# Modulation sums of the dilated stage: from GpSimd to VectorE, behind the product beside them

### What does this kernel compute?

```python
def dilated_mixer(h, w_in, w_out, cos, sin):
    q, k, v, z = jnp.split(h @ w_in, [G * E, 2 * G * E, 2 * G * E + E], axis=-1)
    q = apply_rope(q.reshape(B, S, G, H, Dh), cos, sin)
    k = apply_rope(k.reshape(B, S, G, H, Dh), cos, sin)
    for g in range(G):
        r = DIL_RATES[g]
        o, lse = banded_attention(...)
        ...
    wts = jax.nn.softmax(jnp.stack(lses, axis=0), axis=0)
    o = jnp.sum(wts[..., None] * jnp.stack(outs, axis=0), axis=0)
    return (o.reshape(B, S, E) * jax.nn.silu(z)) @ w_out

# second network
cond = jax.nn.silu(c)
mod = cond @ ada_w[i] + ada_b[i]
sh_m, sc_m, gt_m, sh_f, sc_f, gt_f = jnp.split(mod[:, None, :], 6, axis=-1)
```

### Which lines change?

`mod_line` names VectorE for the 48 modulation blocks of this stage, the call of `sum_block` goes from GpSimd's program to VectorE's, and in VectorE's program it stands behind both halves of product j and its slots, before `take_mod` of the block before. The function called is the same.

```diff
     if m < N_SETUP:
         return ("pe", "dve", "pe", "pool", "pe")[m % 5]
-    return "dve" if m < N_SETUP + N_CONV else "pool"
+    return "dve"
...
                             dve_rope(e, N_G * hd + (j - 2) // 2, j % 2, h)
                         slot(hd, 4 * j + 2 * h + 1)
                     if j >= 2:
+                        sum_block(e, dve_mod, N_SETUP + N_CONV + 6 * hd + j - 2)
                         if before is not None:
                             take_mod(e, before)
                         before = N_SETUP + N_CONV + 6 * hd + j - 2
...
                     for i in range(4):
                         slot(hd, 4 * j + i)
-                    if j >= 2:
-                        sum_block(e, pool_mod, N_SETUP + N_CONV + 6 * hd + j - 2)
```

### What does the profiler show before the change?

The page is one execution under the profiler, slowest core; times in us unless marked ns, Lnnn a source line. Parts: engine busy times, 40 slices in busy tenths (PEclk is TensorE's granted clock), DMA queues, the critical chain, the costliest instruction groups (busy, mean ns, idle before and its releaser), DMA issues.

```text
span 3481.5 us, 37918 instructions
## 1 busy us (share of the span) xinstructions
PE 3062.3 (88%) x14153; PEld 2441.1 (70%) x14153; DVE 1699.9 (49%) x3071; ACT 1269.1 (36%) x2344; POOL 1071.6 (31%) x730
## 2 busy tenths in 40 slices
PE   5999998897797979788778887899789999999997
PEld 5777776776675757567567655566577788888886
DVE  3544445346464464645444517999933432323224
ACT  2311114344444444444453435665342421212122
POOL 2222223433333334233351223322003332323231
PEclk7999999998998989899889998999999999999998
DMA  6232231311121111112121210000002111111111
GB/s 171 61 97 65 81 87 47 124 50 48 49 55 43 49 49 49 49 49 55 43 73 49 72 52 19 1 1 1 1 1 92 42 46 52 44 53 42 56 40 64
DMA packets 313328, 184.56 MB, mean 53 GB/s; under 512 B 9086, under 2 KB 308026, under 8 KB 312890
## 3 DMA queue, kind: packets, MB, share of 16 engines
q1 hardware_dynamic: 313146, 182.12, 18.3%
HBM read 169.50 MB, written 12.60 MB: 52 GB/s over the span
## 4 chain that ended last, share of the span: by engine, by line
PE 53%; DVE 19%; issue 12%; ACT 7%; POOL 5%; DMA 3%; SPq 0%; DVEq 0%; ACTq 0%; POOLq 0%
PE psum L586 44%; DVE work L1439 2%; DVE top L1437 2%; POOL w_lo L564 1%; ACT d_prob L1692 1%; DVE d_prob L1268 1%; DVE rot L1232 1%; DMA w_raw<-in_conv_w_in 1%; PE psum L767 1%; PE psum L946 1%; ACT w_hi L555 1%; ACT swp L1790 1%; PE psum L927 1%; DVE l_g L1290 1%; DVE d_prob L1258 1%
## 5 line engine op out<-in xcount | busy, mean ns | idle before, releaser
L586 PE MATMUL psum<-h_hi,w_hi 128*128 128x512 f32 x2576 | 1066.4, 414 | 82.5 <-ACT swp L1790 36.9
L586 PE MATMUL psum<-h_hi,w_lo 128*128 128x512 f32 x2576 | 1021.3, 396 | 0.0
L586 PE MATMUL psum<-h_lo,w_hi 128*128 128x512 f32 x2576 | 1021.3, 396 | 0.0
L564 POOL TENSOR_TENSOR w_lo<-w_raw,w_hi 128x1024 fp32r<-128x1024 f32 (+4 forms) x221 | 490.1, 2218 | 1548.9 <-ACT w_hi L555 1533.6
L586 PEld LDWEIGHTS psum<-h_hi,w_hi 128*128 128x128 f32 x2576 | 496.9, 193 | 203.3 <-issue 54.8
L586 PEld LDWEIGHTS psum<-h_hi,w_lo 128*128 128x128 f32 x2576 | 494.2, 192 | 108.7
L586 PEld LDWEIGHTS psum<-h_lo,w_hi 128*128 128x128 f32 x2576 | 497.2, 193 | 103.5 <-issue 6.0
L555 ACT ACTIVATE w_hi<-w_raw 128x1024 fp32r<-128x1024 f32 (+4 forms) x221 | 209.4, 948 | 521.6 <-DMA w_raw<-in_conv_w_in 245.4
L1127 DVE SCALAR_TENSOR_TENSOR x<-psum,mod,x 128x512 f32<-128x512 f32 x128 | 95.9, 751 | 305.5 <-PE psum L586 305.4
L1789 ACT ACTIVATE swp<-psum 64x512 f32<-64x512 f32 x96 | 57.0, 594 | 352.5 <-DVE rot L1232 352.5
L1437 DVE MAX8 top<-work 128x8 f32<-128x384 f32 (+5 forms) x192 | 171.2, 892 | 3.3
(11 more groups left out here) (219 smaller groups left out, 4533.8 us busy)
## 6 DMA issues: line engine op xcount, KB each, us to landing
w_raw<-in_dil_w_in SPq DMA_DIRECT2D x64, 512.0 KB, 4.4
w_raw<-in_ada_w SPq DMA_DIRECT2D x48, 512.0 KB, 5.7
w_raw<-in_f_w_in SPq DMA_DIRECT2D x44, 512.0 KB, 3.9
w_raw<-in_conv_w_in SPq DMA_DIRECT2D x32, 512.0 KB, 4.4
w_raw<-in_w_mod SPq DMA_DIRECT2D x32, 512.0 KB, 5.5
w_own<-in_w_mod SPq DMA_DIRECT2D x16, 512.0 KB, 7.6
x_park<-x SPq DMA_DIRECT2D x2, 4096.0 KB, 12.5
x<-x_park SPq DMA_DIRECT2D x16, 512.0 KB, 3.7
```

The source lines that it names most:

```text
L564: e.tensor_tensor(w_lo[:, s % SPLIT, 0:kt, :], w_raw[:, n % RAW, 0:kt, :], hi, ALU.subtract).then_inc(*pool_lo.up("w", s))
L586: mm = e.matmul(to, wp[:, s % SPLIT, k, :], ap[:, k, halves[h]], start=first, stop=end)
```

### How long did it take before?

| | before |
|---|---|
| median of 3 runs | 3479.36 us (3479.15 to 3484.31) |
| profiled execution: its time / span | 3483.33 us / 3481.5 us |
| PE busy | 3062.3 us (88%) |
| DVE busy | 1699.9 us (49%) |
| ACT busy | 1269.1 us (36%) |
| POOL busy | 1071.6 us (31%) |
| dilated heads, 700 to 1800 us: busy PE / DVE / POOL | about 74 to 95% / 44 to 66% / 32 to 44% per 100 us |

### What was predicted before the run?

In the dilated heads neither engine is full; a loop of small waits sets the pace. Delay 6 less relief 2.7, 3.3 us, 40 times, 130 us, less some 20 of slack: about 110 us more, 3590 us (3530 to 3660, eight times in ten).

### What happened to the run time?

Run time went up by 5.1%.

| | before | after |
|---|---|---|
| median of 3 runs | 3479.36 us | 3661.48 us (3658.96 to 3662.58) |
| ratio | | 1.0512, 95% interval 1.0491 to 1.0533 |
| span of the profiled execution | 3481.5 us | 3660.8 us |
| PE / DVE / ACT / POOL busy | 3062.3 / 1699.9 / 1269.1 / 1071.6 us | 3120.2 / 1739.7 / 1269.3 / 832.5 us |
| ScalarE's wait for loads of the dilated weights | 22.7 us in 13 places | 289.8 us in 36 places |

The time rose by 182.1 us. The stretch that rows 2 and 3 show lies in the fifth head, not in the fourth as it is called ahead. From the first step of that head's combination to the same step of the next head it took 153 us before (1234 to 1387 us) and 174 us after (1325 to 1499 us).

The account below looks back on a forecast made before the run.

Parts of the forecast that it names:

- late loads: Dilated heads, behind products 2 to 6: weight load waits for VectorE's later sum, high part begins 6 us later, 40 times.
- VectorE's relief: VectorE's pairs of small multiplies: 3.30 us while GpSimd summed, 0.62 us otherwise; some 2.7 us come back per place.
- slack: At the products' ends in the dilated heads: may hide some 20 us of the 130 us net delay.
- the work of the sums: Sums moved from GpSimd to VectorE, dilated heads: 3.2 us each, 154 us for 48; in the forecast, part of the load's delay.
- The strongest way to the other side: Dilated heads: VectorE runs far enough ahead of ScalarE to hide the later load; only relief stays, 3440 us; faster given 0.06.

Follow-up runs that it names:

- two earlier runs: Kernel after with loads in order w, w, m, m: whole sum at the product's end 3573.44 us; sums cut to their last add 3433.60 us.

### Why the forecast direction held and the size did not

The forecast was 3590 us (3530 to 3660); measured were 3661.48 us, 182 us more than before in place of 111. That is 1.5 us beyond the range, less than the three runs differ among themselves (3658.96 to 3662.58 us). The main cause is the place of VectorE's sums, at the end of the product. With the same sums on the same engine half a product earlier, and nothing else changed, the kernel took 3498.62 us: 163 of the 182 us are the place.

Two costs meet there, each about half of the price. A weight room is given back late, so that ScalarE stands waiting for a load (289.8 us in place of 22.7 us); with only the order of the loads changed this wait was gone and the time fell by 88 us. And the work falls on a stretch in which other engines wait for VectorE and GpSimd disturbs it; with all but the last add of each sum left out, and the rooms still late, the time fell by 94 us.

**The sum of the forecast against the runs.** The forecast added 240 us for the late loads, took off 108 us for VectorE's relief and 20 us for slack, and put the work of the sums at nothing beyond the delay that it causes. The kernel with neither the work nor the late rooms took 3433.60 us; late rooms alone cost 134.0 us more than that, the work alone 139.8 us, and both together 227.9 us, 46 us less than the two prices added. The kernel with neither lies 45.8 us under the kernel before, because GpSimd's sums are gone (25.6 us) and the loads come in the new order (21.7 us); 227.9 less 45.8 is the measured 182. So the delay was put too high, the relief too high, and the work too low. These errors partly cancel, and that the forecast came within 71 us is in part luck.

**The late load: mechanism right, price not.** The forecast said that the load of the weights two products on would start behind VectorE's sum, and the high part 6 us later, in 40 places, 240 us in all. ScalarE's wait for these loads rose by 267 us, 36 waits of 8.05 us, so the wait was sized well. But a us of waiting was not a us of time: taking the wait away by the order of the loads gave back 88 us, and 205.7 us of such waits alone cost 134.0 us. One reason why so little came back is shown: with the load in time, GpSimd's low part mostly falls on VectorE's sum (on 30 of 44 of its multiplies, 8 of 45 before the cure), and a sum takes 4.07 us in place of 2.99 us.

**The work of the sums: the step that failed.** The forecast counted the sum's 3.2 us (2.99 us measured) only as a part of the delay of the load. It has a price of its own: with the loads in time and the sum at the end of the product the kernel took 3573.44 us, 139.8 us above the one without work and lateness. ScalarE's wait for VectorE's rotations rose with it, from 292.3 to 394.1 us. Between the halves of the product, with the loads in time, the sum takes 2.74 us and fills VectorE's wait for TensorE (87.7 us left of 166.6 us), and the kernel took 3482.26 us, 49 us above. How the 91 us between these two divide into the disturbance (48 times 1.33 us, 64 us of VectorE's time) and the filled wait (79 us) was not separated. One price per us of VectorE's work, which two earlier runs suggested (0.77 us per us), was refuted by this run.

**The relief: right for VectorE, too large for the kernel.** The forecast took back 2.7 us in each of 40 places, 108 us, because two small multiplies of VectorE took 3.30 us beside GpSimd's work and 0.62 us without. VectorE did get that time back: its busy time rose by 39.8 us only, though 48 sums of 2.99 us, 144 us, came in, so its other work became some 104 us shorter. But time won back by VectorE was not time won by the kernel. With the new order of loads, sums on GpSimd took 3459.21 us and no sums at all (the last add alone on VectorE) 3433.60 us: 25.6 us, where VectorE's other work became some 61 us shorter. What the relief gave with the rooms late was not measured apart, nor where the rest of it was lost. In the place from which the 2.7 us were read, GpSimd's low part still runs after the change, and the multiplies took 1.62 us there.

**The slack: not measured as such.** The forecast let 20 us of delay be hidden. The nearest figure is the 46 us by which the two prices overlap. That some of VectorE's work costs nothing while it waits for the late exponentials would explain the overlap; it was not tested.

**The strongest way to the other side** was that VectorE runs far enough ahead of ScalarE for the load to hide. It does not: in the chain of waits VectorE's sum, the load of 4.39 us and the high part stand one behind the other, 7.0 us from the end of VectorE's rotation to the high part.

TensorE is slower as well: the same 14153 matmuls kept it busy 57.9 us longer (3062.3 to 3120.2 us), and its granted clock was 0.89 in place of 0.92 from 700 to 1800 us, where its busy time fell from 922.3 to 852.5 us; such a mean is a mixture of the two levels of 1.2 and 2.4 GHz, and 1.00 is the upper one. With the same sums half a product earlier TensorE was busy 3061.7 us and its clock was 0.92 again, so the lower clock came and went with the waits. How much of the 182 us it carries, no run measured apart.

A version that beats both kernels came out: the sums on GpSimd, and only the order of the loads changed (two weight blocks, then two modulation blocks), 3459.21 us, 0.9939 of the time before (0.9927 to 0.9952).

### What carries over to other kernels?

Before work is moved to another engine or to a later place, look for what its end gives back: a buffer given back late stops a load, and the engine that reads the load stops everything behind it in its list. The cost of extra work on an engine is set by its place as much as by its length: the same sums cost 228 us at the end of the product and 65 us between its halves, where the engine waited anyhow (3661.48 and 3498.62 us against 3433.60 us with only the last adds and the loads in time). Nor is a wait worth its length: taking away 289.8 us of waiting gave back 88 us. And time that an engine wins back from a disturbance is not time won by the kernel; here some 61 us of it went with 26 us.

### What did the runs show of the hardware?

VectorE's operations on two SBUF operands and GpSimd's subtraction of the low part slowed each other, in both directions. With the loads in time and the sum at the end of the product, two adds that take 1.15 us in the kernel after took 3.20 us, and the low part beside them 3.15 us in place of 2.34 us; where four multiplies a product were added on VectorE beside GpSimd's sums, each took 1390 ns on average, the shortest 691 ns. The low part began at 1327.76 us, inside a VectorE multiply that ended at 1328.68 us, 0.92 us later, and was longer by 0.81 us.

The Trainium skill, "SBUF — State Buffer", section "Who interferes with whom", says that a VectorE instruction with two SBUF inputs contends with a GpSimd instruction that reads SBUF, that the shared port pair is an exclusive lock, and that issue order decides who blocks. This trace agrees: the multiply was first and the low part became longer by nearly their overlap, and then the adds were held up until about the end of the low part (1330.91 us) and ended at 1331.91 us.

Not foreseen was how often this happens: at the end and at the head of the product alike, with the loads in time, the multiply of the sum took longer on average (1606 and 1605 ns) than in the kernel after and between the halves (1217 ns). In the timelines, 700 to 2000 us, a low part overlapped 30 of 44 of these multiplies at the end and 22 of 43 at the head, 8 of 45 in the kernel after and none of 43 between the halves. In the place shown the reason is that ScalarE makes the high part, which releases the low part, right behind its last exponentials of a product (1326.63 us), just before VectorE ends the same product (1327.46 us).
